# Hybrid encoder block: both scan directions of the state-space mixer in one set of weights, another order of the front, and another order of the first three expert batches

### What is the reference?

```python
proj = x @ w_in                                   # q k v o | gates | z xbc dt
y_ml = mlstm_both_directions(q, k, v, gates) normed, * sigmoid(o)
xbc  = silu(conv5(xbc) + conv_b);  xs, Bm, Cm = split(xbc)
dt   = softplus(dt_pre + dt_bias);  A = -exp(a_log)
# Mamba-2, for each direction (backward on flipped time):
y[t] = sum over s <= t of (Cm[t] . Bm[s]) * exp(acum[t] - acum[s]) * dt[s] * xs[s]
y_ssm = rms_norm((y_fwd + y_bwd + d_skip * xs) * silu(z))
h    = layer_norm(ALPHA * x + [y_ml, y_ssm] @ w_out)
out  = layer_norm(ALPHA * h + routed_experts(h) + shared_expert(h))
```

### What does the change do?

- Front: the first unit of 1 MB now comes ahead of the gate columns, in quarters, with its two halves interleaved; the gate columns come after it into another bank. Eight matmuls of zeros stand ahead of it.
- State-space mixer: the factor dt goes into the exponent as ln(dt), so that the multiplication of xs by dt (line 1659) and the transposes of dt are gone. Both directions multiply the same xs, so their weights are added and one matmul of 256 columns does what one of 256 and one of 128 did.
- Order of the front: eight of the sixteen convolutions stand ahead of the mLSTM weights; the state-space scores and the transposes of xs stand after two of the four V units rather than after all; two units of O move from the mLSTM products to the state-space groups, whose units are spread differently.
- Experts: batch 1 runs gate and up ahead of the down products of batch 0; the gathers of batches 0 to 2 stand after their gate and up; the last static loads no longer wait for the routing, and batch 2's come behind them.

```diff
             for i in range(FIRST):
-                sp.dma_start(wgi[:, k], a["wgi"][:, k]).then_inc(s_gatew[i], 16)
-            sp.dma_start(unit[0][:, 0:UNIT // 2], a["wc"][0][:, 0:UNIT // 2]).then_inc(s_first, 16)
-            sp.dma_start(unit[0][:, UNIT // 2:], a["wc"][0][:, UNIT // 2:]).then_inc(unit_full[0], 16)
+                c = slice(i * UNIT // FIRST, (i + 1) * UNIT // FIRST)
+                sp.dma_start(unit[0][:, c], a["wc"][0][:, c]).then_inc(s_first[i], 16)
+            sp.dma_start(wgi, a["wgi"]).then_inc(s_gatew, 16)
...
+            for c in range(PLACES, PARTS * STATIC):
+                load_first(c)
             sp.wait_ge(eid_ready, 1)
             load_batch(BETWEEN, None)
-            for c in range(PLACES, PARTS * STATIC):
-                load_first(c)
...
+            pe.wait_ge(zeros_ready, 1)
+            for i in range(FRONT_PE):
+                nc.tensor.matmul(bank[7][:, :], nothing[:, 0:P], nothing[:, :], start=True, stop=True)
             for k in range(KD):
                 if k % (KD // FIRST) == 0:
-                    pe.wait_ge(s_gatew[k // (KD // FIRST)], 32)
-                mm = nc.tensor.matmul(bank[0][:, 0:S], wgi[:, k, :], xT[:, k, :],
+                    pe.wait_ge(s_first[k // (KD // FIRST)], 32)
+                for j in range(2):
+                    mm = nc.tensor.matmul(bank[CPAIR % 2][:, j * S:(j + 1) * S],
+                                          unit[0][:, (2 * k + j) * P:(2 * k + j + 1) * P], xT[:, k, :],
+                                          start=(k == 0 and j == 0), stop=(k == KD - 1), skip_group_check=True)
+            mm.then_inc(proj_ready, 1)
+            pe.wait_ge(s_gatew, 16)
+            for k in range(KD):
+                mm = nc.tensor.matmul(bank[6][:, 0:S], wgi[:, k, :], xT[:, k, :],
                                       start=(k == 0), stop=(k == KD - 1))
...
-            for n in range(VSTEP, OSTEP):
+            for n in range(VSTEP, VSTEP + 2):
                 project_unit(n)
 
             pe.wait_ge(conv_silu, 4)
...
+            for n in range(VSTEP + 2, OSTEP):
+                project_unit(n)
...
             for g in range(G):
                 fam = 1 + g
-                for n in ZROWS[g]:
+                for n in AHEAD_OF[g]:
                     project_unit(n)
-                pe.wait_ge(weight_ready, (fam + 1) * NB)
-                pe.wait_ge(xdt_ready, 4)
+                pe.wait_ge(weight_ready, weights_upto(fam))
...
-                    for d, s, first, last in ((0, 0, True, False), (0, 1, False, False),
-                                              (1, 0, False, False), (1, 1, False, True)):
+                    for s in range(T):
                         for i in range(2):
...
-                            mm = nc.tensor.matmul(to, xdt[:, d, s, col:col + HP], mv_w, start=first, stop=last,
-                                                  skip_group_check=True)
+                            mm = nc.tensor.matmul(to, xs[:, s, col:col + HP], both[s][:, :, j, :], start=(s == 0),
+                                                  stop=(s == T - 1), skip_group_check=True)
...
+            convs(0, EARLY_CONV[0])
             for hd in range(H):
                 misc_copy(M_ST + hd, st[:, hd, :, :], mbank(M_ST + hd, 2))
+            convs(*EARLY_CONV)
             dve.wait_ge(misc_evac, M_ST + H)
-            weights(0)
-            for c in range(CT):
-                dve.wait_ge(proj_evac, CPAIR + 4 + c // 2)
-                conv(c)
+            ml_weights()
+            convs(EARLY_CONV[1], CT)
...
+                if not late:
+                    gather_next()
                 if not first:
-                    gather_next()
                     pe.wait_ge(hidden_ready, p)
...
+                if second:
+                    down_first()
+                elif scatters:
                     pe.wait_ge(ylo_ready, n * 2)
...
-                if first:
+                if late and not second:
                     gather_next()
-                    gate_tables()
-                    pe.wait_ge(gathered, 3)
+                    if first:
+                        gate_tables()
+                    pe.wait_ge(gathered, p * 2 + 3)
```

More of the change, by code:

```diff
@@ L76 @@
 MASKED_AT = [1, 1, 2, 3, 3, 4]
+SSM_ORDER = (0, 3, 1, 2, 5, 4)
+SSM_BANKED = (1, 2, 4, 5)
 UNIT = 8 * KIB
@@ L86 @@
 CONV_AT = 4
+EARLY_CONV = (6, 8)
 FIRST = 4
@@ L110 @@
 SHARED_B = 10
-SQUARES_AFTER = 1
+SQUARES_AFTER = 3
 SPLIT_K = 10
@@ L116 @@
 ROUTE_PE = 6
+FRONT_PE = 8
 LAST = 4
@@ L198, in build @@
         g_z, g_nz, g_u, g_w, g_r, g_s, g_s2, g_p, g_sp, g_dec, g_cum, g_x, g_it, g_m, g_tr, g_zero = tmp
+        g_dt, g_log = [at(O_W + (16 + i) * S, S, rows=R) for i in range(2)]
         wgi = at(O_HML, KD, 2 * R)
@@ L287, in build @@
         s_rc = sem("s_rc")
+        zeros_ready = sem("zeros_ready")
         s_ident = sem("s_ident")
@@ L295, in build @@
         rows_masked = sem("rows_masked")
-        s_gatew = [sem(f"s_gatew{i}") for i in range(FIRST)]
-        s_first = sem("s_first")
+        s_gatew = sem("s_gatew")
+        s_first = [sem(f"s_first{i}") for i in range(FIRST)]
         s_late = sem("s_late")
@@ L335, in build @@
         ml_read = sem("ml_read")
-        xdt_ready = sem("xdt_ready")
+        dt_ready = sem("dt_ready")
+        log_dt = sem("log_dt")
         ssm_ready = sem("ssm_ready")
@@ L407, in build, with weights_upto, exp_bank @@
         assert MIXED[1][1] == OUNITS
+        def weights_upto(fam):
+            return NB + fam * len(SSM_BANKED)
+        def exp_bank(n):
+            return bank[2 + n % 2][:, :].rearrange("p (j t) -> p j t", j=4)
         SRC = {(d, t): [b for b, (bd, _, bt, _) in enumerate(BLOCKS) if (bd, bt) == (d, t)]
@@ L505, in build @@
             order[True, b] = []
[L508 to L511, removed]
+        static_loads = [(b, part, q) for b, part in ((0, 0), (0, 1), (1, 0), (1, 1), (0, 2), (1, 2))
+                        for q in range(2)]
+        static_loads += [(b, part, q) for b in STATIC_AT[2:] for part in range(PARTS) for q in range(2)]
+        for b, part, q in static_loads:
+            take(None, b, [(part, q)])
+        between = loads_of(BETWEEN, None)
+        for whole in between[:-2]:
             take(None, BETWEEN, whole)
-        c = 2 * PLACES
-        for b, whole in static_loads[PLACES:]:
-            take(None, b, whole)
+        c = 2 * PLACES + 2
+        for whole in between[-2:]:
+            take(None, BETWEEN, whole)
         for b in range(STATIC_AT[-1] + 1, FIRST_B):
@@ L636, in load_batch @@
                         sp.dma_start(dst, src).then_inc(last_piece if piece == 0 else full[i], 16)
-            assert [home(STATIC_AT[c // 6], None, c % 6 // 2, c % 2) for c in range(PLACES)] == list(range(PLACES))
+            assert [home(b, None, part, q) for b, part, q in static_loads[:PLACES]] == list(range(PLACES))
             for c in range(20, PLACES):
@@ L651, in _ @@
             load_first(19)
+            sp.wait_ge(ssm_ready, 4)
+            load_first(13)
             for u in range(4):
@@ L798, in misc, with unit_loads, project_unit @@
                 return bank[4 + m % 2]
-            def project_unit(n):
+            def unit_loads(u):
+                return u // RING_U + (u % RING_U > 0)
+            def project_unit(n, halves=(0, 1)):
                 bank_free(n)
                 u = n - 1
[L805 to L808, removed]
+                pe.wait_ge(unit_full[u % RING_U], 16 * unit_loads(u))
                 w = unit[u % RING_U]
-                for j in range(2):
-                    if u == 0 and j == 1:
-                        pe.wait_ge(unit_full[0], 16)
+                for j in halves:
                     for k in range(KD):
@@ L841, in _ @@
                     ps = misc(M_COL)
[L842 to L845, removed]
+                    for t in range(T):
+                        mm = nc.tensor.transpose(ps[:, t * R:(t + 1) * R], g_tr[:, t * P:(t + 1) * P], ident[0:R, 0:R])
                     mm.then_inc(misc_ready, 1)
@@ L1159, in _, with down_columns, down_first @@
             prefixes()
+            def down_columns(ps, i, f, c, n):
+                if c < 512:
+                    return ps[:, 0:n], place[i][:, f * 512:(f + 1) * 512]
+                w_f = place[i][:, D:2 * D].rearrange("p (j f n) -> p j f n", j=2, f=2)[:, :, f, :]
+                if n == 512:
+                    return ps[:, :].rearrange("p (j n) -> p j n", j=2), w_f
+                return ps[:, 0:n], w_f[:, c // 256 - 2, :]
+            def down_first():
+                pe.wait_ge(hidT_read, 1)
+                pe.wait_ge(gathered, 4)
+                pe.wait_ge(tokT_read, 2)
+                for q in range(2):
+                    pe.wait_ge(signal(0, None, 2, q), landed(0, None, 2, q))
+                for half in range(2):
+                    for f in range(2):
+                        for q in range(2):
+                            i = home(0, None, 2, q)
```

(185 more changed lines are left out.)

70 lines of the change are left out of this document (22 added, 48 removed).

### What does the profiler show before the change?

How to read it: one execution, slowest core, us unless ns; L and a number is a source line. 1 busy time by engine, 2 the same in 40 slices (tenths; PEclk the granted TensorE clock), 3 DMA queues, 4 the chain that set the end, 5 groups by cost and what they waited for, 6 DMA issues and landing times.

```text
span 744.4 us, 11025 instructions
## 1 busy us (share of the span) xinstructions
PE 702.9 (94%) x4456; PEld 410.1 (55%) x4456; DVE 258.9 (35%) x633; ACT 162.2 (22%) x340; POOL 47.0 (6%) x65
## 2 busy tenths in 40 slices
PE   7999999999999999999999999999997949999983
PEld 6888888888864455445444445444443424444431
DVE  2501599766757085222112211022221201222115
ACT  0010422407950043112111111111111111111111
POOL 0220020320320020100000000000000000000000
PEclk9999999999999999999999999999999979999998
DMA  8954444544399548999999999999999999999993
GB/s 336 408 186 162 168 172 157 182 170 156 127 373 376 225 155 352 351 386 425 425 420 431 425 427 434 428 425 424 429 427 427 425 429 421 427 423 424 416 400 132
DMA packets 30946, 251.01 MB, mean 337 GB/s; under 512 B 4000, under 2 KB 4800, under 8 KB 10032
## 3 DMA queue, kind: packets, MB, share of 16 engines
q1 hardware_dynamic: 27792, 240.78, 79.1%
q0 software_dynamic: 2448, 8.48, 3.3%
q10 hardware_dynamic: 656, 1.05, 0.4%
HBM read 249.31 MB, written 1.11 MB: 336 GB/s over the span
## 4 chain that ended last, share of the span: by engine, by line
PE 68%; DMA 16%; DVE 9%; SPq 4%; issue 1%; ACT 1%; DVEq 0%
PE bank L1212 19%; PE bank L820 16%; DMA arena<-in_we_dram 15%; PE bank L963 7%; PE bank L1280 7%; PE bank L1131 6%; DVE arena L1603 5%; PE bank L1149 4%; SPq L627 2%; PE bank L934 1%; PE bank L900 1%; SPq L615 1%; SPq L629 1%; PE bank L1289 1%; ACT bank L1368 1%
## 5 line engine op out<-in xcount | busy, mean ns | idle before, releaser
L1212 PE MATMUL bank<-arena 128*64 128x512 f32 (+2 forms) x1008 | 195.8, 616 | 15.5 <-DMA arena<-in_we_dram 15.5
L820 PE MATMUL bank<-arena 128*128 128x256 f32 x768 | 167.7, 379 | 0.0
L820 PEld LDWEIGHTS bank<-arena 128*128 128x128 f32 x768 | 145.6, 190 | 20.5 <-issue 0.4
L1212 PEld LDWEIGHTS bank<-arena 128*64 128x64 f32 (+2 forms) x1008 | 56.2, 128 | 105.1 <-issue 102.7
L1280 PE MATMUL bank<-arena 128*64 128x512 f32 (+2 forms) x512 | 87.8, 584 | 1.5 <-DVE arena L1922 1.4
L1131 PEld LDWEIGHTS bank<-onehotb,h_part 128*128 128x128 bf16 x1152 | 64.5, 98 | 18.6 <-issue 18.6
L1131 PE MATMUL bank<-onehotb,h_part 128*128 128x128 bf16 x1152 | 68.4, 219 | 0.0
L1905 DVE TENSOR_REDUCE arena<-bank 64x1 f32<-64x3 f32 (+1 forms) x64 | 10.1, 158 | 167.7 <-PE bank L1230 167.2
L1928 DVE TENSOR_TENSOR y_lo<-bank,y_hi 128x512 fp32r<-128x512 f32 (+1 forms) x49 | 33.3, 680 | 96.5 <-ACT y_hi L1513 71.7
L963 PE MATMUL bank<-arena 128*128 128x512 f32 x128 | 55.3, 592 | 0.0
L1280 PEld LDWEIGHTS bank<-arena 128*32 128x32 f32 (+1 forms) x512 | 24.9, 122 | 51.9 <-issue 43.5
(11 more groups left out here) (276 smaller groups left out, 493.6 us busy)
## 6 DMA issues: line engine op xcount, KB each, us to landing
arena<-in_we_dram SPq DMA_DIRECT2D x82, 1024.0 KB, 18.0
arena<-in_we_dram SPq DMA_DIRECT2D x17, 3072.0 KB, 29.9
arena<-in_we_dram SPq DMA_DIRECT2D x22, 2048.0 KB, 29.5
arena<-in_wc_dram SPq DMA_DIRECT2D x15, 1024.0 KB, 10.9
arena<-in_wn_dram SPq DMA_DIRECT2D x8, 1024.0 KB, 4.8
arena<-in_wo_dram SPq DMA_DIRECT2D x8, 1024.0 KB, 4.5
apart<-in_we_dram SPq DMA_DIRECT2D x7, 1024.0 KB, 29.5
arena<-decay_rows POOLq DMA_DIRECT2D x5, 1024.0 KB, 7.1
```

The source lines that it names most:

```text
L820: mm = nc.tensor.matmul(bank[n % 2][:, j * S:(j + 1) * S], wk, xk, start=(k == 0), stop=(k == KD - 1))
L1212: mm = nc.tensor.matmul(bank[0][rows[q], :], hc[v][:, k, rows[q]], place[at_q[part][q]][:, c:c + 512], start=(k == 0), stop=(k == KD - 1))
```

### How fast was the old version?

| what | value |
|---|---|
| time, median of 3 runs | 746.08 us |
| the profiled execution's own time | 746.24 us |
| its span | 744.4 us |
| TensorE (PE) busy | 702.9 us, 94% |
| VectorE (DVE) busy | 258.9 us, 35% |
| ScalarE (ACT) busy | 162.2 us, 22% |
| granted TensorE clock, mean over the span | 0.984 |
| moved by DMA | 251.01 MB, mean 337 GB/s |

### Did it help?

The kernel now needs 1.1% less time.

| | before | after |
|---|---|---|
| median | 745.83 us (743.68 to 746.19, 4 runs) | 736.33 us (735.99 to 737.36, 4 runs) |
| profiled execution, its span | 746.24 us, 744.4 us | 737.36 us, 735.5 us |
| TensorE busy | 702.9 us | 700.3 us |

The ratio is 0.9891, with a 95% interval of 0.9871 to 0.991: 9.5 us less by the medians, 8.1 us by the ratio, 6.7 to 9.6 us by its interval. The profiled execution of the changed kernel is the slowest of its four.

The account below looks back on a forecast made before the run. TensorE was taken to bound the kernel up to the experts, the DMA the expert stream. Savings of 2.4, 3.7, 0.5, 0.8 and 2 us sum to 9.4 us, 746.1 to 736.7 us; range 732 to 742 in 8 cases of 10.

Parts of the forecast that it names:

- The two limits, one behind the other: Whole kernel: TensorE bounds everything up to the experts, the DMA the expert stream; an earlier front moves the end with it.
- The start: First records of the front: zero products in TensorE's idle wait bring early records near the later pace; 2.4 us net.
- The 0.6 us: First transfers of the front: each first quarter brings more bytes, taking some 0.6 us off a 3.0 us gain.
- The state-space groups: Four state-space groups: 128 of 256 and 128 columns go, a third of 2.75 us each; 3.7 us.
- The transposes of dt: State-space mixer in the front: the transposes of dt that go are worth some 0.5 us.
- The 0.8 us in which TensorE was idle: Front, between 120 and 130 us: convolutions moved forward should close TensorE's idle time of 0.8 us.
- The front as a whole: All work ahead of the experts: start, state-space groups, transposes of dt and idle time together, 7.4 us.
- The experts: First expert batches, 290 to 300 us: new order of batches and loads recovers half of 3.8 us lost stream; 2 us.
- The stall on the other side: State-space mixer: early scores find convolutions unready, or groups wait for exponentials; 13 us, giving about 750 us; chance of slower 0.06.

### Why was the prediction right?

The main cause of the 9.5 us is that the expert stream, which runs at 422 GB/s in the changed kernel and 423 in the one before, stands 7.3 to 7.7 us earlier from 100 MB on; about 5.8 us of lead come from work that TensorE no longer does, or does faster, in the front, and the rest from the first expert batches. Two runs split it: the new front with the old experts' order took 739.14 us, 6.0 us less than the kernel before (745.15 us), and the new experts' order on the old front took 741.56 us, 3.6 us less. They add up to 9.6 us.

- **The two limits, one behind the other.** The prediction held that TensorE bounds the front, the DMA the stream, and that an earlier front moves the end with it. That was right. With the new front alone the experts start 6.80 us earlier and the same bytes are moved 6.6 us earlier. With the removed state-space columns put back as extra work, 3.4 us of TensorE time, the end came 2.5 to 3.2 us later.
- **The start, 2.4 us forecast.** Ahead of the change TensorE's first 16 records, the gate columns, took 6.52 us, 3.0 us more than at the later pace; products of zeros in the wait for the first transfer were to win that back, less 0.6 us for larger first transfers. In the profile of the changed kernel the second unit of weights starts 1.95 us earlier; in the profiles of three runs that changed other places it starts 2.35, 2.77 and 2.66 us earlier. The forecast lies among them. Most of it is the zeros: with them left out that unit starts 0.55 us earlier, and the kernel took 737.83 instead of 736.33 us. The 0.6 us, which the prediction gave without a working, is also about there: in two of the profiles the first unit runs at the later pace, but its second half waits for the input until 8.6 to 8.8 us, and it takes 7.64 us where 32 records at 216 ns would be 6.91.
- **The state-space groups, 3.7 us forecast.** One matmul of 256 columns in place of 256 and 128 was to save a third of each group's 2.75 us. The four groups went from 10.85 to some 7.6 us, 3.3 us in all; the last two had taken 5.35 us together, a little less than two of 2.75.
- **The transposes of dt, 0.5 us forecast.** Too much, and given without a row: the gap between the units around them went from 0.65 us (46.20 to 46.85) to 0.51 us (44.26 to 44.77).
- **The 0.8 us in which TensorE was idle.** The prediction put it down to convolutions that came too late, and had them moved forward. The wait for them, 0.76 us at the state-space scores, is gone; a new one of 0.27 us, of the third group for its weights, takes some of it back. So 0.5 us came. The scores' own new place has no part in it: with the scores put back behind all four V units, and the convolutions still early, that wait is gone too, and the kernel took 735.7 us, no longer than with the scores forward. No run put the convolutions back alone.
- **The front as a whole.** 1.95, 3.3, 0.14 and 0.5 us make 5.9, and the output projection starts 5.79 us earlier. Forecast were 7.4 us; alone the new front was worth 6.0.
- **The experts, 2 us forecast.** At the low end: 3.6 us alone on the old front; undone on the new one they cost 2.8 us by the medians and 1.8 by the ratios. The prediction took half of the bytes lost between 290 and 300 us. On the old front the new order moves 0.6 MB more in that stretch, 1.4 us of stream, loses 0.2 MB in the next 10 us and gains 0.8 MB more between 310 and 330 us, where the prediction did not look. TensorE gains nothing there: it begins batch 3 at 338.27 us, at 338.03 before. What of it the loads' order gave and what the batches' order, no run parted.
- **The stall on the other side, 13 us.** The prediction feared that scores moved forward would find the convolutions not ready, or that the groups would wait for exponentials. All that came of it is the 0.27 us above. ScalarE is busy 14.31 of 20 us between 180 and 200 us, where it was busy 18.95, and TensorE 19.73 of 20.

The mechanism was right, and so was the range. That the sum came within 0.1 us of the measured medians, 9.4 us forecast and 9.5 measured, is luck: the front's terms were 1.4 us too large together and the experts' up to 1.6 us too small, and by the ratio the whole gain is 8.1 us.

The two profiled spans differ by 8.9 us where the stream's lead is 7.7. The other 1.2 us go with the new experts' order. From the moment when 245 MB are moved to the end the kernel before takes 27.7 us, and 27.5 with the new front and the old experts' order; in all five profiles with the new experts' order it takes 26.0 to 26.5. What in the last batches makes it so, no run separated.

### What carries over to other kernels?

Where a stream of weights at the DMA's full rate ends the kernel, ask what frees its first places: time spared on the engine that frees them passes to the end nearly whole: with the new front alone 6.8 us of lead gave 6.7 us between the two profiled executions, and 6.0 us by the medians. Count the columns that a merge takes away at the pace of the records around them; that term came out at 3.3 for 3.7 us. A new order of work on an engine without gaps gained nothing by itself, as with the scores' place; a new order of batches and loads, by which the stream came forward, gained 3.6 us alone. And look at more than one profile of a start before judging it: the same code began its second unit anywhere from 15.81 to 16.63 us.

### What was not expected of the hardware?

The granted clock reads 1.00, the level of 2.4 GHz, in the first ten microseconds with and without the zeros, while the first records run at about half the later pace. The zeros in the trace of the changed kernel (min/median/max ns, first and last start us), and below them records of the same shape much later in the kernel before (busy us, mean ns):

```profile
L840 PE MATMUL bank<-nothing x8: 609/634/634, 1.2 to 4.1; 128*128 128x512 bf16 x8
```

```profile
L1019 PE MATMUL bank<-h_part,identb 128*128 128x512 bf16 x6 | 1.5, 379 | 0.0
```

All eight ran at 609 to 634 ns against 379, and followed each other at some 0.42 us (1.2 to 4.1 for eight starts) where the later six take 1.5 us together; so a slow start shows in the durations of the records and not in the granted clock. TensorE had done nothing before them. The Trainium skill, page "TensorE: Matmul & The Clock Gate", section "What's actually happening", says that an idle array starts at 1.2 GHz and goes to 2.4 GHz with activity; the durations agree, and the column does not. The same page of the Trainium skill warns in "Seeing it yourself" that the recorded clock events can be unreliable, which this trace bears out.

How long the slow start lasts differs between executions of the same start. Windows of the changed kernel and then of the run with the scores put back:

```profile
5.00:10.00 5.00, 5.00 (x19) 4.23 (x20) 0.00 (x0) 0.00 (x0) 0.00 (x0) 1.00 1.04 378
```

```profile
5.00:10.00 5.00, 4.81 (x22) 3.85 (x23) 0.00 (x0) 0.00 (x0) 0.00 (x0) 1.00 1.00 345
```

That is 19 records, and 22 with a wait of 0.19 us among them, at the same 1.00 in the column; without the zeros there are 12, and later 24 to 25. The starts of the second unit, 0.4 to 0.8 us earlier in the other profiles, come for the most part from it; what decides the length no run shows.
